# From the merged branches to the router by single token tiles, in a transformer and mixture-of-experts kernel

## The diff under test

From the last `w_branch_a_2` product on, the tiles go one after the other. Tile 0's merged rows are turned in front of tile 1's second branch product; `w_out_2` is computed with both halves for tile 0 (tile 1's merged rows are turned between them), then both for tile 1; tile 0's normalised rows are turned in the middle of the last of these. The router and the shared product of tile 0, and the copying of its rows, stand ahead of tile 1's turn; tile 1's shared product is cut after 6 of 8 blocks, and the counts stand between its parts. The products of the shared expert's two halves on VectorE and its turn move behind the sorting. The sums of squares, the roots and the scalings are reordered by tile to match, and banks and scratch regions move so that the tiles do not meet.

```diff
-        self.norm_order = ["mix", "mem", "mixed", "cross", "ctx", "ffn", "final", "lat", "cm", "rec", "post", "moe", "post2"]
+        self.norm_order = [(name, t) for name in ("mix", "mem", "mixed", "cross", "ctx", "ffn", "final", "lat", "cm", "rec")
+                           for t in range(NT)]
+        self.norm_order += [("post", 0), ("moe", 0), ("post", 1), ("moe", 1), ("post2", 0), ("post2", 1)]
         self.scaled_order = ["mix", "mem", "cross", "ctx", "ffn", "lat", "moe"]
...
-        self.routing = [Routing(self, t * 600) for t in range(NT)]
+        self.routing = [Routing(self, 1024 + t * 512) for t in range(NT)]
         self.r_bias, self.slot_index = spare[:, 1024:1024 + N_EXP], spare[:, 1088:1088 + SEQ]
         self.earlier = spare[:, 1344:1344 + P]
         self.route = spare[:, 64:64 + NT * N_EXP].rearrange("p (t e) -> p t e", t=NT)
...
-    tensor_turn(k, pe, "moe_turn", k.normed, k.KD, (4, 5, 6, 7), [(S["scaled"], k.scaled_at("moe", t)) for t in range(NT)])
     tensor_router(k, pe)
     tensor_experts(k, pe)
 
 
-def tensor_turn(k, pe, name, rows, n_blocks, banks, ready):
+def tensor_turn(k, pe, name, rows, n_blocks, banks, ready, tiles=range(NT)):
 
     jobs = [(t, k0) for t in range(NT) for k0 in range(0, n_blocks, 4)]
     for n, (t, k0) in enumerate(jobs):
+        if t not in tiles:
+            continue
         u = k.use((name, n), banks[n % len(banks)])
         pe.wait_ge(k.emptied[u.b], u.n - 1)
         pe.wait_ge(*ready[t])
...
-def tensor_unit_whole(k, pe, name, left_ready):
+def tensor_tile_whole(k, pe, name, t, left_ready, middle=None):
+
     u = k.units[name]
-    for t in range(NT):
-        o = tensor_open(k, pe, u, t)
-        pe.wait_ge(k.S[f"front{u.slot}_landed"], u.landed)
-        pe.wait_ge(k.S[f"back{u.slot}_landed"], u.landed)
-        pe.wait_ge(*left_ready)
-        for r in range(u.kd):
-            mm = pe.e.matmul(o[:, :], u.left[:, r, t * P:(t + 1) * P], k.slots[u.slot][:, r, :], start=(r == 0),
-                             stop=(r == u.kd - 1))
-        mm.then_inc(pe.up(k.filled[2 * u.slot + t]), 1)
-        u.done = pe.last
+    o = tensor_open(k, pe, u, t)
+    pe.wait_ge(k.S[f"front{u.slot}_landed"], u.landed)
+    pe.wait_ge(k.S[f"back{u.slot}_landed"], u.landed)
+    pe.wait_ge(*left_ready)
+    for r in range(u.kd):
+        if r == u.kd // 2 and middle is not None:
+            middle()
+        mm = pe.e.matmul(o[:, :], u.left[:, r, t * P:(t + 1) * P], k.slots[u.slot][:, r, :], start=(r == 0),
+                         stop=(r == u.kd - 1))
+    mm.then_inc(pe.up(k.filled[2 * u.slot + t]), 1)
+    u.done = pe.last
 
 
...
 def tensor_merge(k, pe):
+
+
+    def turn_merged(t):
+        tensor_turn(k, pe, "merged_turn", k.merged, k.KD, (4, 5, 6, 7), [(k.S["merged_ready"], 2 * t + 2)] * NT, [t])
     for t in range(NT):
         for half in range(2):
             tensor_branch(k, pe, "w_branch_a_2", t, half, lambda x: k.rec_t[:, x, :], k.uses["rec_turn", 1].emptied,
                           2 * t + half)
-    tensor_turn(k, pe, "merged_turn", k.merged, k.KD, (4, 5, 6, 7), [(k.S["merged_ready"], 2 * NT)] * 2)
-    for j in range(2):
-        tensor_unit_whole(k, pe, ("w_out_2", j), k.uses["merged_turn", 3].emptied)
+            if (t, half) == (1, 0):
+                turn_merged(0)
+    tensor_tile_whole(k, pe, ("w_out_2", 0), 0, k.uses["merged_turn", 1].emptied)
+    turn_merged(1)
+    tensor_tile_whole(k, pe, ("w_out_2", 1), 0, k.uses["merged_turn", 1].emptied)
+    tensor_tile_whole(k, pe, ("w_out_2", 0), 1, k.uses["merged_turn", 3].emptied)
+    tensor_tile_whole(k, pe, ("w_out_2", 1), 1, k.uses["merged_turn", 3].emptied, lambda: tensor_moe_turn(k, pe, 0))
+
+
+def tensor_moe_turn(k, pe, t):
+    tensor_turn(k, pe, "moe_turn", k.normed, k.KD, (4, 5, 6, 7), [(k.S["scaled"], k.scaled_at("moe", t))] * NT, [t])
+
+
+def tensor_scores(k, pe, t):
+    S, N_EXP = k.S, k.N_EXP
+    u = k.use(("router", t), t)
+    pe.wait_ge(k.emptied[u.b], u.n - 1)
+    pe.wait_ge(S["router_landed"], 16)
+    pe.wait_ge(*k.uses["moe_turn", 2 * t + 1].emptied)
+    for x in range(k.KD):
+        mm = pe.e.matmul(k.bank[u.b][:, 0:N_EXP], k.act_t[:, x, t * P:(t + 1) * P], k.w_router[:, x, :], start=(x == 0),
+                         stop=(x == k.KD - 1))
+    mm.then_inc(pe.up(k.filled[u.b]), 1)
+
+
+def tensor_rows_turn(k, pe, t):
+
+    for half in range(2):
+        u = k.use(("rows_turn", 2 * t + half), (2, 3, 6, 7)[2 * t + half])
+        pe.wait_ge(k.emptied[u.b], u.n - 1)
+        for x in range(4):
+            mm = pe.e.transpose(k.bank[u.b][:, x * P:(x + 1) * P], k.act_t[:, 4 * half + x, t * P:(t + 1) * P], k.ident[:, :])
+        mm.then_inc(pe.up(k.filled[u.b]), 1)
+
+
+def tensor_shared(k, pe, t, lo, hi):
+
+    if lo == 0:
+        u = k.use(("shared", t), 4 + t)
+        pe.wait_ge(k.emptied[u.b], u.n - 1)
+        pe.wait_ge(k.S["shared_gu_landed"], 16)
+    for x in range(lo, hi):
+        mm = pe.e.matmul(k.bank[4 + t][:, :], k.act_t[:, x, t * P:(t + 1) * P], k.shared_gu[:, x, :], start=(x == 0),
+                         stop=(x == k.KD - 1))
+    if hi == k.KD:
+        mm.then_inc(pe.up(k.filled[4 + t]), 1)
 
 
 def tensor_router(k, pe):
     S, N_EXP = k.S, k.N_EXP
-    for t in range(NT):
-        u = k.use(("router", t), t)
-        pe.wait_ge(k.emptied[u.b], u.n - 1)
-        pe.wait_ge(S["router_landed"], 16)
-        pe.wait_ge(*k.uses["moe_turn", 2 * t + 1].emptied)
-        for x in range(k.KD):
-            mm = pe.e.matmul(k.bank[u.b][:, 0:N_EXP], k.act_t[:, x, t * P:(t + 1) * P], k.w_router[:, x, :], start=(x == 0),
-                             stop=(x == k.KD - 1))
-        mm.then_inc(pe.up(k.filled[u.b]), 1)
-    for t in range(NT):
-        u = k.use(("shared", t), 4 + t)
-        pe.wait_ge(k.emptied[u.b], u.n - 1)
-        pe.wait_ge(S["shared_gu_landed"], 16)
-        for x in range(k.KD):
-            mm = pe.e.matmul(k.bank[u.b][:, :], k.act_t[:, x, t * P:(t + 1) * P], k.shared_gu[:, x, :], start=(x == 0),
-                             stop=(x == k.KD - 1))
-        mm.then_inc(pe.up(k.filled[u.b]), 1)
+    tensor_scores(k, pe, 0)
+    tensor_rows_turn(k, pe, 0)
+    tensor_shared(k, pe, 0, 0, k.KD)
+    tensor_moe_turn(k, pe, 1)
+    tensor_scores(k, pe, 1)
+    tensor_shared(k, pe, 1, 0, 6)
+    tensor_rows_turn(k, pe, 1)
     u = k.use("counts", 2)
     pe.wait_ge(k.emptied[2], u.n - 1)
     pe.wait_ge(S["chosen_ready"], NT)
@@ -1213,12 +1255,7 @@
     pe.e.matmul(o[:, 2 * N_EXP:3 * N_EXP], k.ones[:, :], k.chosen[:, 0, :], start=True, stop=False)
     pe.e.matmul(o[:, 2 * N_EXP:3 * N_EXP], k.ones[:, :], k.chosen[:, 1, :], start=False, stop=True).then_inc(
         pe.up(k.filled[2]), 1)
-    for n, (t, k0) in enumerate((t, k0) for t in range(NT) for k0 in (0, 4)):
-        u = k.use(("rows_turn", n), 4 + n)
-        pe.wait_ge(k.emptied[u.b], u.n - 1)
-        for x in range(4):
-            mm = pe.e.transpose(k.bank[u.b][:, x * P:(x + 1) * P], k.act_t[:, k0 + x, t * P:(t + 1) * P], k.ident[:, :])
-        mm.then_inc(pe.up(k.filled[u.b]), 1)
+    tensor_shared(k, pe, 1, 6, k.KD)
     u = k.use("sort_turn", 3)
     pe.wait_ge(k.emptied[3], u.n - 1)
     pe.wait_ge(S["placed"], 1)
@@ -1228,14 +1265,6 @@
             at = (NT * n + t) * P
             mm = pe.e.transpose(k.bank[3][0:N_EXP, at:at + P], rows[:, t, :], k.ident[:, :])
     mm.then_inc(pe.up(k.filled[3]), 1)
-    u = k.use("shared_turn", 6)
-    pe.wait_ge(k.emptied[6], u.n - 1)
-    pe.wait_ge(*k.uses["shared", 1].emptied)
-    for x in range(2):
-        for t in range(NT):
-            mm = pe.e.transpose(k.bank[6][:, x * k.SEQ + t * P:x * k.SEQ + (t + 1) * P],
-                                k.shared_act[:, t, x * P:(x + 1) * P], k.ident[:, :])
-    mm.then_inc(pe.up(k.filled[6]), 1)
     u = k.use("sorted", 2)
     pe.wait_ge(k.emptied[2], u.n - 1)
     pe.wait_ge(*k.uses["sort_turn"].emptied)
@@ -1249,6 +1278,14 @@
         at = (2 * NT + n) * N_EXP
         mm = pe.e.matmul(k.bank[2][0:1, at:at + N_EXP], rows, k.sorting, start=True, stop=True)
     mm.then_inc(pe.up(k.filled[2]), 1)
+    u = k.use("shared_turn", 4)
+    pe.wait_ge(k.emptied[4], u.n - 1)
+    pe.wait_ge(*k.uses["shared", 1].emptied)
+    for x in range(2):
+        for t in range(NT):
+            mm = pe.e.transpose(k.bank[4][:, x * k.SEQ + t * P:x * k.SEQ + (t + 1) * P],
+                                k.shared_act[:, t, x * P:(x + 1) * P], k.ident[:, :])
+    mm.then_inc(pe.up(k.filled[4]), 1)
 
 
...
-    for j in range(2):
-        scalar_copies(k, act, ("w_out_2", j), k.y2, j)
-    act.own()
-    for t in range(NT):
+    for t in range(NT):
+        for j in range(2):
+            u = k.uses[("w_out_2", j), t]
+            act.wait_ge(*u.filled)
+            act.e.activation(k.y2[:, t, j * UNIT:(j + 1) * UNIT], k.bank[u.b][:, :], ACT.Copy).then_inc(act.empties(u), 1)
+            act.own()
         scalar_squares(k, act, k.y2[:, t, :], k.small[:, 200 + t:201 + t], k.D ** -0.5, S["squared"])
```

(98 more changed lines are left out.)

## The program it belongs to

```python
rms_norm_2(x, g) = x * rsqrt(mean(x * x) + EPS) * g

# end of the token mixer of the second block (a: recurrence branch, bm: gated branch)
y = sigmoid(ga) * (a @ w_a) + sigmoid(gb) * (bm @ w_b)
y_lat = y @ w_o
x_lat = x_lat + gt1 * rms_norm_2(y_lat, g_post_mix[l])
h2_lat = rms_norm_2(x_lat, g_pre_ffn[l]) * (1.0 + sc2) + sh2      # 256 tokens x 1024

def moe_ffn(h, ...):
    scores = sigmoid(h @ w_router)                                # 64 experts
    sel = scores + b_router
    # the 4 best of 8 groups by the sum of their two best, then the 8 best experts in them
    w = scores of the chosen / their sum * 2.5
    # every expert on the tokens that chose it, block by block
    acc[tok] += swiglu_2(h[tok], w_gu[e], w_down[e]) * w
    return acc + swiglu_2(h, w_sh_gu, w_sh_down)                  # the shared expert
x_lat = x_lat + gt2 * rms_norm_2(f_lat, g_post_ffn[l])
```

## Baseline

| | |
|---|---|
| time, median of 3 runs | 1408.45 us (1407.98 to 1414.21) |
| the profiled execution | 1412.65 us, span 1410.9 us, granted TensorE clock 0.968 |
| TensorE matmul busy | 1314.2 us (93%) |
| VectorE, ScalarE, GpSimd busy | 543.7, 451.1, 28.2 us |
| DMA | 349.84 MB, mean 248 GB/s |

### Profiler output for the unedited kernel

The page is one execution under the profiler, slowest core; times in us unless marked ns, Lnnn a source line. Parts: engine busy times, 40 slices in busy tenths (PEclk is TensorE's granted clock), DMA queues, the critical chain, the costliest instruction groups (busy, mean ns, idle before and its releaser), DMA issues.

```text
span 1410.9 us, 19356 instructions
## 1 busy us (share of the span) xinstructions
PE 1314.2 (93%) x7577; PEld 823.7 (58%) x7578; DVE 543.7 (39%) x943; ACT 451.1 (32%) x732; POOL 28.2 (2%) x60
## 2 busy tenths in 40 slices
PE   6999898899999999899998878899999999999996
PEld 3766675766677787678875436544444444444442
DVE  3325743365444546644655215122222222222222
ACT  3325533254544535555552112011111111111111
POOL 0000000010000000000000010000000000000000
PEclk9999899999999999999999997799999999999998
DMA  9773234156987655456510292289999999999991
GB/s 341 257 257 120 90 124 145 60 179 219 302 288 235 202 178 180 164 172 208 179 59 0 99 371 98 102 324 413 409 415 411 408 401 412 407 412 415 409 408 43
DMA packets 113390, 349.84 MB, mean 248 GB/s; under 512 B 6286, under 2 KB 33412, under 8 KB 105009
## 3 DMA queue, kind: packets, MB, share of 16 engines
q1 hardware_dynamic: 110920, 343.91, 65.0%
q10 hardware_dynamic: 2408, 5.11, 1.0%
HBM read 347.93 MB, written 1.07 MB: 247 GB/s over the span
## 4 chain that ended last, share of the span: by engine, by line
PE 85%; DVE 7%; ACT 3%; DMA 2%; issue 1%; SPq 1%; POOL 1%; ACTq 0%; POOLq 0%; DVEq 0%
PE bank L1323 16%; PE bank L845 10%; PE bank L847 10%; PE bank L846 10%; PE bank L1338 8%; PE bank L811 4%; PE bank L1346 3%; PE bank L1170 2%; PE bank L1307 2%; PE bank L1347 2%; PE bank L1308 2%; PE bank L825 2%; PE bank L875 2%; PE bank L1315 1%; PE bank L1202 1%
## 5 line engine op out<-in xcount | busy, mean ns | idle before, releaser
L2075 DVE TENSOR_TENSOR weights_low<-weights,ffn_split_weights_high 128x1024 fp32r<-128x1024 f32 x76 | 92.6, 1224 | 113.7 <-ACT ffn_split_weights_high L1589 113.7
L1323 PE MATMUL bank<-weights,mem_t 128*32 128x512 f32 (+1 forms) x992 | 113.2, 594 | 0.0
L1323 PE MATMUL bank<-work,mem_t 128*32 128x512 f32 (+1 forms) x992 | 113.2, 594 | 0.0
L1589 ACT ACTIVATE ffn_split_weights_high<-weights 128x1024 fp32r<-128x1024 f32 x76 | 80.2, 1058 | 93.2 <-PE bank L847 92.9
L2603 DVE TENSOR_TENSOR result_low<-bank,result 128x512 fp32r<-128x512 f32 x64 | 44.2, 691 | 126.0 <-ACT result L1889 126.0
L1866 ACT ACTIVATE work<-bank 128x256 f32<-128x256 f32 x32 | 12.3, 384 | 233.7 <-PE bank L1323 233.7
L2597 DVE SCALAR_TENSOR_TENSOR work<-work,small,bank 128x256 f32<-128x256 f32 x32 | 15.4, 481 | 176.5 <-ACT work L1866 176.5
L2075 DVE TENSOR_TENSOR weights_low<-weights,lat_split_weights_high 128x1024 fp32r<-128x1024 f32 x43 | 52.5, 1224 | 56.8 <-ACT lat_split_weights_high L1589 56.8
L1889 ACT ACTIVATE result<-bank 128x512 fp32r<-128x512 f32 x64 | 38.2, 597 | 109.4 <-PE bank L1338 109.4
L1323 PEld LDWEIGHTS bank<-work,mem_t 128*32 128x32 f32 (+1 forms) x992 | 31.9, 111 | 67.1 <-issue 66.8
L1323 PEld LDWEIGHTS bank<-weights,mem_t 128*32 128x32 f32 (+1 forms) x992 | 31.9, 111 | 67.1 <-issue 66.8
(11 more groups left out here) (399 smaller groups left out, 2419.3 us busy)
## 6 DMA issues: line engine op xcount, KB each, us to landing
work<-in_w_expert_gu SPq DMA_DIRECT2D x32, 2048.0 KB, 11.8
weights<-in_w_expert_gu SPq DMA_DIRECT2D x32, 2048.0 KB, 11.1
weights<-in_w_in SPq DMA_DIRECT2D x40, 1024.0 KB, 5.2
work<-in_w_expert_down SPq DMA_DIRECT2D x32, 1024.0 KB, 10.6
side_slot<-in_w_expert_down SPq DMA_DIRECT2D x32, 1024.0 KB, 8.3
side_slot<-in_w_ada SPq DMA_DIRECT2D x12, 2048.0 KB, 8.3
weights<-in_w_gate SPq DMA_DIRECT2D x22, 512.0 KB, 4.9
weights<-in_w_up SPq DMA_DIRECT2D x22, 512.0 KB, 5.9
```

Source lines behind the costliest of these rows:

```text
L1323: mm = e.matmul(k.bank[b][lo:hi, :], k.gathered[s][:, x, lo:hi], k.gu[s][:, own * k.KD + x, :], start=(x == 0), stop=(x == k.KD - 1))
L1589: act.e.activation(u.split.weights_high[:, chunk.at:chunk.at + STEP, :], k.slots[u.slot][:, c:c + STEP, :], ACT.Copy).then_inc(act.up(S["w ...
L2075: dve.e.tensor_tensor(low, k.slots[u.slot][:, c:c + STEP, :], high, ALU.subtract).then_inc(dve.up(S["weights_low"]), 1)
```

## Expected

TensorE was taken to set the pace at the seam, losing time to waits and a halved clock. Removing 20.7 us and adding about 2.2 and 1.5 gave -17, so 1391.5 us, range 1386 to 1400.

## On the chip

The edit saved 1.1% of the run time.

| | before | after |
|---|---|---|
| median of 5 runs each | 1408.45 us (1407.98 to 1414.21) | 1396.0 us (1393.41 to 1399.68) |
| ratio after to before | | 0.9889, 95% interval [0.9865, 0.9913] |
| profiled execution, its time and span | 1412.65, 1410.9 us | 1393.41, 1391.7 us |
| granted TensorE clock over the span | 0.968 | 0.977 |

The account below looks back on a forecast made before the run.

Parts of the forecast that it names:

- idle time for the norms: Between output product and first gather: TensorE's 9.72 us of idling for both tiles' norms was to be removed.
- half clock in router and shared product: After the turns: router's 7.06 us at clock 0.50 was to halve, shared product's 15.80 us to lose about 2.
- turns: half clock, and the wait for act_t: At the turns: half of 3.65 us was to go with full clock; waiting for one tile's act_t adds about 2.2.
- waits and turns around the merged rows: At the merged turns: the wait around them, 1.60 us in front plus their copies, was to go, about 1.7 us.
- choice of experts laid open: Behind tile 1's router: choosing its experts, no longer hidden under a whole shared product, was to add about 1.5 us.
- tail up to the gather: Before the gather: row copies and the shared expert's VectorE products leave the way to the sorting, saving about 2 us.
- the slow clock: Turns, router and shared product: full clock was to save 5.3 us in the first two, about 2 in the third.
- The gain should arrive whole: Expert loop: TensorE busy 31.00 of 31.00 us, DMA at 0.97; both start earlier, so all 17 us should reach the end.
- The counter-case: Both tiles' router, shared and turn work: short gaps keep clock 0.50, costing 21 us, about 1413 us; within 0.5% given 0.06.

## Afterwards

### Why the prediction was right, and where its sum was not

The forecast was 17 us less, 1391.5 us, range 1386 to 1400. Measured were 12.4 us by the first medians (1408.45 to 1396.0 us) and 16.9 us by a second series (1412.64 to 1395.75); in the traces the changed part is 17.5 us shorter (110.49 to 93.03). The amount in the seam was right, but some terms that make it up were not.

**Main cause.** The kernel gains because the norms of each tile, a chain through ScalarE, GpSimd and VectorE, now run under TensorE work of the other tile. Before, TensorE stood idle 9.7 us for both tiles' norms; after, the turns of both tiles find their rows ready. Two undone parts show it. With tile 0's shared product moved behind tile 1's turn and router, TensorE idled 5.8 us again and the time rose to 1402.0 us from 1395.75. With the output products unit by unit instead of tile by tile, it idled 5.0 us and the time was 1402.6 us; in the traced execution the seam was 9.2 us longer, the rest beside the idle time being mostly half clock.

**The terms.** From the first branch product to the first expert's product:

| | forecast | traces |
|---|---|---|
| idle time for the norms | -9.7 | -9.7 |
| half clock in router and shared product | -5.5 | -2.0: router 6.85 to 1.73 + 3.42, shared product 15.85 to 6.87 + 6.91 + 1.77 |
| turns: half clock, and the wait for act_t | -1.8 + 2.2 | -0.7 (4.16 to 3.43) |
| waits and turns around the merged rows | -1.7 | -2.0, though tile 0's turn (0.9) now stands in this stretch too |
| choice of experts laid open | +1.5 | 0 |
| tail up to the gather | -2 | -1.8 (6.74 to 4.97) |
| gather to first expert product | 0 | -1.2 (15.50 to 14.26, clock 0.69 to 0.76) |
| sum | -17 | -17.5 |

The total was right partly by luck, because errors cancelled: the clock in router and shared product brought 3.5 us less than forecast, and the turns 1.1, the choice of experts 1.5 and the gather 1.2 us more. The term that was mis-sized is the clock, "the slow clock, half of turns and router, 5.3 us, and about 2 of the shared product's 15.80", 7.3 us together: the traces give 2.0 in router and shared product. (The 13.7 us for the shared product at full clock should be 13.9, since 32 matmuls at 27.72/64 us take 13.86; that changes nothing.) Two things were wrong in the term. First, the turns were priced by TensorE's time, but VectorE set the length of that stretch, by applying tile 1's norm and then copying tile 0's turned blocks: with ten filling matmuls in the kernel before, the turns ran at full clock, 2.1 instead of 3.65 us of TensorE, and the stretch still took 4.16 us. Second, the forecast put the slow clock down to the 9.7 us of idle time, and expected router and shared product at full clock without it. With that time filled in the kernel before, the router was still granted 0.55, behind three short gaps of 1.14, 0.55 and 1.49 us, and the kernel took 1411.4 against 1412.6 us, no measurable change (ratio 0.9994 [0.9981, 1.0008]). In the changed kernel tile 0's router did run at 1.00, but tile 1's, behind a wait of 2.4 us for act_t, took 3.4 us at a clock of 0.50 where tile 0's took 1.7. The waiting of 2.2 us that was added to the forecast did come (2.39), but it takes the place of waiting that was there before, under both tiles' turns, so it is no cost beside the old stretch.

**The choice of experts** was forecast to be laid open for 1.5 us, since tile 1's no longer stands under a whole shared product. It stayed hidden. VectorE could begin tile 0's at 846.9 us, before tile 1's router had started, so that tile 1's experts were chosen at 855.9, 2.4 us before TensorE came to the counts. The margin is thin: with tile 1's router at full clock the counts waited 0.8 us for this choice.

**The tail** came out as sized (2 us forecast, for the row copies and the shared expert's VectorE passes that leave the way to the sorting; 1.8 in the traces). With the old order of counts, shared product and VectorE's passes put back in the changed kernel, the time from tile 1's router to the gather grew from 15.6 to 18.3 us, but only about 1.1 us of that is waiting; 1.4 us is that some small products came to run at half clock. So about 1 us of waiting is shown to hang on the order, in one trace; whether the half clock comes of those waits is not shown.

**"The gain should arrive whole"** was right. From the first expert's product to the end it took 511.0 us before, 511.3 after, and 510.9 to 511.1 in the traces of the six later runs. Whatever the seam saves comes off the end.

**The counter-case**, the clock at 0.50 through both tiles' work with about 1413 us, did not come. Tile 0's 9.5 us of router, copies and shared product, which follow directly on the output product, ran at 1.00. For tile 1's router it did come true.

**The distance to the first medians** (1396.0 against 1391.5, 12.4 against 17) lies mostly in the number that the forecast was counted down from. The kernel before had a median of 1408.45 us in the first series, but 1412.64 and 1412.57 us in the two later ones, and the trace from which the forecast took its terms is of an execution of 1412.65 us; 17 less than that is 1395.7. The changed kernel's medians agree, 1396.0 and 1395.75 us. Where in the kernel those 4.2 us lie is not shown, since none of the executions near 1408 us was traced. The part ahead of the seam can hold them: the first branch product started anywhere from 787.4 to 792.8 us in the eight traces, though the work up to there is the same in all, while the seam itself took 93.03 and 93.11 us in the two traces of the changed kernel. What makes the upstream part vary was not tried.

### What to carry to other kernels

Where a norm chain stands between two products of all tiles, finish one tile first and put the other tile's independent products (here the second half of the output product and a shared expert) into the chain's time; check for each chain that there is enough such work, since each product moved away brought 5 to 6 us of idle time back. Price half-clock work only where TensorE itself sets the length of the stretch, and do not expect a filler in one long wait to keep the clock if short gaps follow it. When two versions differ by 1%, compare them event to event across the changed stretch; the part ahead of it moved by 5 us by itself. And count a forecast down from the execution whose trace it was read from, or from a median of many: here the first series' median of the kernel before lay 4.2 us below that of thirteen later runs.

### What the runs showed of the hardware

The granted clock fell in a place with one gap of 2.39 us behind busy TensorE time (tile 1's router at 0.50), and stayed at 1.00 there when the gap was filled with matmuls. But the length of the gap does not say where it falls: with the output products unit by unit, the same gap of 2.39 us stood behind busy TensorE time at 1.00, and the router behind it ran at 1.00 (1.97 us); the clock fell only in the shared product that followed (0.76). In the kernel before, with its long wait filled, it fell to 0.55 behind gaps of 1.14, 0.55 and 1.49 us although the 8.75 us ahead of them were full. The Trainium skill, page "TensorE: Matmul & The Clock Gate", section "A second HAM failure mode: psum-queue depth-cycling", reports from another kernel that frequent small idle times between groups of matmuls made the clock swing between its two levels (1.2 and 2.4 GHz); the fall behind the three short gaps agrees with that.

Clock kept at one place was partly or wholly given back at the next. With the gap filled, the router and shared product of tile 1 saved 3.4 us (router 3.64 to 1.95, first part of the shared product 7.07 to 5.37), the next stretches ran at 0.54 and 0.76 instead of 0.66 and 0.82, and the kernel came out at 1394.6 against 1395.75 us, within the scatter. With the output products unit by unit, router and first part of the shared product saved 1.6 us (10.34 to 8.71), and from the gather to the first expert's product it took 16.8 instead of 14.3 us, the gather at 0.50 throughout. Why the clock fell at the gather stays open.
